# Gates, transposes and chunk states of a gated linear recurrence done between the blocks of its input projection

## The edit

The low parts of `win` move from GpSimd to VectorE, and its blocks lose the extra scaling on ScalarE. The blocks are reordered so that values come before queries. The gate arithmetic is cut into pieces of one or four heads that stand between the blocks on VectorE and ScalarE. The transposes of values stand behind blocks 23 to 25 and those of keys behind 25 to 27, the products of the chunk states behind 29 to 31, each copied out behind the next block. The arithmetic of the lower bound moves ahead, into the expert layer before. Scores, masks and the loop over the heads stay as they were. The diff, cut to its core:

```diff
-BY_POOL = {"wq0", "ua0", "wq1", "ua1", "win"}
+BY_POOL = {"wq0", "ua0", "wq1", "ua1"}
...
+            if k == 2:
+                split_lo(v, "win", 0, 1)
...
+                if L == 0 and b == 66:
+                    hg_lb_start_dve(v, cnt)
+                if L == 0 and b == 71:
+                    hg_lb_dve(v, cnt)
+            if L == 0:
+                split_lo(v, "win", 0, 0)
...
+        def hg_values_pe(pe, j):
+            pe.wait_ge(hg_ev, 16)
+            if j:
+                pe.wait_ge(hg_tvc, j)
+            hg_transpose_pe(pe, VT, 0, j, hg_tv)
+
+        def hg_keys_pe(pe, j):
+            pe.wait_ge(hg_m, 4)
+            if j:
+                pe.wait_ge(hg_tkc, j)
+            hg_transpose_pe(pe, KD, 2, j, hg_tk)
+
+        def hg_chunk_pe(pe, c):
+            pe.wait_ge(hg_tvc, 3)
+            pe.wait_ge(hg_tkc, 3)
+            if c >= 2:
+                pe.wait_ge(hg_S, c - 1)
+            j, r0 = c // 2, CH * (c % 2)
+            for h in range(HH):
+                mm = nc.tensor.matmul(ps[:, 2 * (c % 2) + h // 4, (h % 4) * P:(h % 4 + 1) * P],
+                                      ktok[j][r0:r0 + CH, h * P:(h + 1) * P], vtok[j][r0:r0 + CH, h * P:(h + 1) * P],
+                                      start=True, stop=True)
+            mm.then_inc(hg_kv, 1)
+
...
+            def between(b):
+                if b in (8, 9):
+                    heads_ = slice(4 * (b - 8), 4 * (b - 8) + 4)
+                    act.wait_ge(hg_f, 8 * (b - 7))
+                    nc.scalar.activation(h3(Bc)[:, heads_, :], h3(Bc)[:, heads_, :], ACT.Ln).then_inc(hg_log, 1)
+                elif b == 14:
+                    act.wait_ge(hg_cum, 8)
+                    nc.scalar.activation(QI, CU, ACT.Exp).then_inc(hg_e, 1)
+                elif b == 16:
+                    act.wait_ge(hg_d, 3)
+                    nc.scalar.activation(QM, D1, ACT.Exp).then_inc(hg_e, 1)
+                elif b == 17:
+                    nc.scalar.activation(KM, D1, ACT.Exp, scale=-1.0).then_inc(hg_e, 1)
+                elif b == 18:
+                    act.wait_ge(hg_d, 6)
+                    nc.scalar.activation(KD, Bc, ACT.Exp).then_inc(hg_e, 1)
+                elif b == 19:
+                    act.wait_ge(hg_ev, 16 + QUICK)
+                    nc.scalar.activation(h3(Q_)[:, 0:QUICK, :], h3(Q_)[:, 0:QUICK, :], ACT.Silu).then_inc(hg_e, 1)
+                elif 23 <= b < 26:
+                    hg_values_act(act, b - 23)
+                elif b >= 28:
+                    act.wait_ge(hg_tvc, 3)
+                    act.wait_ge(hg_tkc, 3)
+                    dst, k, src = ((vst, 0, vtok), (vst, 2, vtok), (kst, 0, ktok), (kst, 1, ktok))[b - 28]
+                    nc.scalar.activation(band(dst, k), src[2][0:TS, :], ACT.Copy, scale=SC).then_inc(hg_tvc, 1)
+
...
+        def hg_in_dve(v, cnt):
...
+            def gate(h):
+                v.wait_ge(hg_ev, h + 1)
+                f, k_ = h3(Bc)[:, h, :], h3(K_)[:, h, :]
+                vv.tensor_scalar(f, f, oml[:, h:h + 1], lb[:, h:h + 1], ALU.mult, ALU.add).then_inc(hg_f, 1)
+                cnt.add(vv.tensor_scalar(k_, k_, oml[:, h:h + 1], None, ALU.mult))
+                v.wait_ge(hg_f, 2 * h + 1)
+                vv.tensor_scalar(f, f, F_LEAST, None, ALU.max).then_inc(hg_f, 1)
+
+            def scan(h):
+                v.wait_ge(hg_log, h // 4 + 1)
+                vv.tensor_tensor_scan(h3(CU)[:, h, :], carry[:, :], h3(Bc)[:, h, :], 0.0, ALU.mult,
+                                      ALU.add).then_inc(hg_cum, 1)
...
+            def state(c):
+                kv = ps[:, 2 * (c % 2):2 * (c % 2) + 2, :].rearrange("p b (h v) -> p (b h) v", h=4)
+                v.wait_ge(hg_kv, c + 1)
+                if c == 0:
+                    vv.tensor_copy(sall[0], kv).then_inc(hg_S, 1)
+                else:
+                    v.wait_ge(hg_S, c)
+                    cnt.link(tt(sall[c], sall[c - 1], dec[:, :, c:c + 1].to_broadcast([P, HH, P]), ALU.mult))
+                    tt(sall[c], sall[c], kv, ALU.add).then_inc(hg_S, 1)
+
+            for b in range(32):
+                if b + 2 < 32:
+                    split_lo(v, "win", *divmod(b + 2, RING))
+                if 1 <= b < 9:
+                    gate(b - 1)
+                elif 10 <= b < 14:
+                    for h in (2 * (b - 10), 2 * (b - 10) + 1):
+                        scan(h)
+                elif b == 14:
+                    v.wait_ge(hg_cum, 8)
+                    from_middle(prompt(D1, 0), prompt(CU, 0))
+                elif b == 15:
+                    from_middle(prompt(D1, 1), prompt(CU, 1))
+                    from_middle(sample(D1), sample(CU))
+                elif b == 16:
+                    to_last(prompt(Bc, 0), prompt(CU, 0))
+                elif b == 17:
+                    to_last(prompt(Bc, 1), prompt(CU, 1))
+                    to_last(sample(Bc), sample(CU))
+                elif b == 18:
+                    v.wait_ge(hg_e, 1)
+                    cnt.add(vv.tensor_copy(dec[:, :, 0:NCH], h3(QI)[:, :, CH - 1:TP:CH]))
+                    cnt.link(vv.tensor_copy(dec[:, :, NCH:12], h3(QI)[:, :, TP + LS - 1:T:LS]))
+                elif b in (19, 20):
+                    v.wait_ge(hg_e, 3)
+                    times(KM, K_, b - 19)
+                elif b in (21, 22):
+                    v.wait_ge(hg_e, 4)
+                    times(KD, K_, b - 21)
+                elif b in (23, 24):
+                    v.wait_ge(hg_ev, 24)
+                    v.wait_ge(hg_e, 5)
+                    times(QI, Q_, b - 23)
+                elif 25 <= b < 28:
+                    keys_out(b - 25)
+                elif b in (28, 29):
+                    times(QM, Q_, b - 28)
+                elif b == 30:
+                    state(0)
+                    v.wait_ge(hg_m, 8)
+                    for j in range(3):
+                        vv.memset(pp[j], 0.0).then_inc(hg_z, 1)
+            state(1)
+            v.wait_ge(hg_tvc, 7)
+            for dst, k, src in ((vst, 1, vtok), (kst, 2, ktok)):
+                vv.scalar_tensor_tensor(out=band(dst, k), in0=src[2][0:TS, :], scalar=SC, in1=band(dst, 0),
+                                        op0=ALU.mult, op1=ALU.subtract).then_inc(hg_tkc, 1)
+            for c in range(2, NCH):
+                state(c)
+
...
         def hg_pe(pe):
             mm_, tr = nc.tensor.matmul, nc.tensor.transpose
             pe.wait_ge(hg_ev, 32)
-            pe.wait_ge(hg_m, 4)
-
-
-            for j, (t0, w) in enumerate(TILES):
-                if j:
...
-            split_pool(g, "win")
...
-        "win": c(np.concatenate([win[8:16], win[0:8], win[16:24], win[24:32]])),
+        "win": c(np.concatenate([win[8:16], win[16:24], win[0:8], win[24:32]])),
```

More of the change, by code:

```diff
@@ L1811, in peer_v_act, with peer_v_dve @@
             sample_gelu_act(act, L)
+            if L == 0:
+                hg_lb_act(act)
             per_block(act, f"v{L}", split, none, 17, following=["win"] if L == 0 else [])
-        def peer_v_dve(v, L):
+        def peer_v_dve(v, cnt, L):
             v.wait_ge(pmul[L], GROUPS)
@@ L1858, in h3 @@
             return a.rearrange("p (h t) -> p h t", h=HH)
-        Bc, K_, Q_, VT, GS, QM, QI, KM, KD, D1 = (unit(k) for k in range(10))
+        Bc, K_, D1, VT, GS, QM, QI, KM, KD, Q_ = (unit(k) for k in range(10))
         CU = bg(U * 10, U)
@@ L1887, in build @@
         lbr = sb("lbr", [P, 2, KC])
-        lb, oml = (small[:, 8 * k:8 * k + 8] for k in range(2))
-        lt = [small[:, 16 + 8 * k:24 + 8 * k] for k in range(4)]
+        lb, oml = (small[:, 200 + 8 * k:208 + 8 * k] for k in range(2))
+        lt = [small[:, 216 + 8 * k:224 + 8 * k] for k in range(4)]
         dec = small[:, 64:64 + 12 * HH].rearrange("p (h c) -> p h c", h=HH)
@@ L1954, in build, with hg_lb_start_dve @@
         N_MASK = 10
-        def hg_lb_dve(v, cnt):
+        def hg_lb_start_dve(v, cnt):
             vv = nc.vector
@@ L1962, in hg_lb_dve @@
             vv.tensor_tensor(lt[2], lbr[:, 1, :], lt[0], ALU.subtract).then_inc(hg_lbm, 1)
+        def hg_lb_dve(v, cnt):
+            vv = nc.vector
             v.wait_ge(hg_lbe, 2)
@@ L1979, in hg_lb_act, with hg_transpose_pe @@
                 nc.scalar.activation(lt[k], lt[k], ACT.Exp).then_inc(hg_lbe, 1)
-        def hg_in_pe(pe):
[L1982 to L1994, removed]
+        def hg_transpose_pe(pe, src, bank, j, done):
+            t0, w = TILES[j]
+            for h in range(HH):
+                mm = nc.tensor.transpose(ps[0:w, bank + h // 4, (h % 4) * P:(h % 4 + 1) * P],
+                                         h3(src)[:, h, t0:t0 + w], ident[:, :])
+            mm.then_inc(done, 1)
@@ new lines, in hg_in_pe, with after @@
+        def hg_in_pe(pe):
+            def after(i, k, first):
+                b = i * RING + k
+                if 23 <= b < 26:
+                    hg_values_pe(pe, b - 23)
+                if 25 <= b < 28:
+                    hg_keys_pe(pe, b - 25)
+                if b >= 29:
```

(86 more changed lines are left out.)

## The program it belongs to

```python
proj = h @ w_in                                # 1024 x 4096: q, gate, value, output gate
q = silu(q); logf = log(lb + (1-lb)*sigmoid(fz)); k = (1-lb)*sigmoid(-fz)
b = cumsum(logf)                               # within chunks of 64 tokens
scores = (q*exp(b-b_mid)) @ (k*exp(b_mid-b)).T # causal, o_intra = scores @ v
kv = (k*exp(b_last-b)).T @ v                   # one matrix per chunk
S = decay*S + kv; o_inter = (q*exp(b)) @ S     # over four chunks
out = (rmsnorm(o) * silu(g)) @ w_out
```

## Baseline

| what | before |
|---|---|
| time of the profiled execution | 2098.26 us |
| its span | 2096.5 us |
| TensorE busy | 1864.5 us (89%) |
| VectorE busy | 1685.0 us (80%) |
| ScalarE busy | 1289.7 us (62%) |
| GpSimd busy | 554.1 us (26%) |
| input projection, first block to last evacuation | about 1061 to 1180 us |
| transposes and their copies | 1180.2 to 1188 us |
| scores and chunk products | 1186.7 to 1200 us |
| loop over the heads and output projection | from 1202.7 us |

### Profiler output for the unedited kernel

The page is one execution under the profiler, slowest core; times in us unless marked ns, Lnnn a source line. Parts: engine busy times, 40 slices in busy tenths (PEclk is TensorE's granted clock), DMA queues, the critical chain, the costliest instruction groups (busy, mean ns, idle before and its releaser), DMA issues. The chain is left out here.

```text
span 2096.5 us, 48804 instructions
## 1 busy us (share of the span) xinstructions
PE 1864.5 (89%) x17644; PEld 1611.2 (77%) x17644; DVE 1685.0 (80%) x3251; ACT 1289.7 (62%) x2656; POOL 554.1 (26%) x460
## 2 busy tenths in 40 slices
PE   2354899899999999999988878989999999999998
PEld 1243677788889888888866656778898898888887
DVE  8998578878888788889843696797888897887996
ACT  7532588566565555555588575785566555555554
POOL 0783078200000022213157402790000001221230
PEclk7555999999999999999999859999999999999999
DMA  2000434555556588889854205455555566888994
GB/s 90 26 1 7 154 128 161 171 181 172 177 173 210 181 298 299 304 279 332 279 201 150 69 17 187 131 171 191 172 180 171 179 210 220 303 302 270 320 329 164
DMA packets 107550, 396.30 MB, mean 189 GB/s; under 512 B 12976, under 2 KB 12976, under 8 KB 107056
## 3 DMA queue, kind: packets, MB, share of 16 engines
q1 hardware_dynamic: 88416, 318.37, 44.0%
q0 software_dynamic: 19024, 76.59, 11.8%
HBM read 388.72 MB, written 6.19 MB: 188 GB/s over the span
## 5 line engine op out<-in xcount | busy, mean ns | idle before, releaser
L229 ACT ACTIVATE wsp<-ring 128x512 f16<-128x512 f32 x1200 | 749.9, 629 | 631.3 <-PE ps L292 604.5
L290 PE MATMUL ps<-hs,wsp 128*128 128x256 f16 (+1 forms) x2672 | 739.5, 277 | 42.1 <-POOL wsp L240 30.1
L292 PE MATMUL ps<-hs,wsp 128*128 128x256 f16 (+1 forms) x2672 | 739.3, 277 | 0.0
L291 PE MATMUL ps<-hs,wsp 128*128 128x256 f16 (+1 forms) x2672 | 739.2, 277 | 0.0
L290 PE MATMUL ps<-hT,wsp 128*128 128x256 f16 x2048 | 560.4, 274 | 6.3 <-DVE hT L1822 6.3
L292 PE MATMUL ps<-hT,wsp 128*128 128x256 f16 x2048 | 560.4, 274 | 0.0
L291 PE MATMUL ps<-hT,wsp 128*128 128x256 f16 x2048 | 560.3, 274 | 0.0
L242 DVE SCALAR_TENSOR_TENSOR wsp<-ring,wsp 128x512 f16<-128x512 f32 x560 | 374.4, 689 | 137.6 <-ACT wsp L229 135.8
L249 DVE SCALAR_TENSOR_TENSOR wsp<-ring,wsp 128x1024 f16<-128x1024 f32 x216 | 264.1, 1224 | 103.0 <-ACT wsp L229 98.8
L290 PEld LDWEIGHTS ps<-hs,wsp 128*128 128x128 f16 x2672 | 262.1, 98 | 91.7 <-POOL wsp L240 32.8
L240 POOL TENSOR_TENSOR wsp<-ring,wsp 128x512 f16<-128x512 f32 x208 | 272.2, 1328 | 159.3 <-ACT wsp L229 157.8
(11 more groups left out here) (303 smaller groups left out, 2083.8 us busy)
## 6 DMA issues: line engine op xcount, KB each, us to landing
ring<-in_v SPq DMA_DIRECT2D x256, 512.0 KB, 5.9
ring<-in_ub SPq DMA_DIRECT2D x216, 512.0 KB, 3.9
ring<-in_ua SPq DMA_DIRECT2D x40, 512.0 KB, 4.2
ring<-in_wq SPq DMA_DIRECT2D x32, 512.0 KB, 3.7
ring<-in_win SPq DMA_DIRECT2D x32, 512.0 KB, 3.7
ring<-in_glu SPq DMA_DIRECT2D x16, 512.0 KB, 3.7
big<-in_hgs POOLq DMA_DIRECT2D x1, 4096.0 KB, 13.2
ring<-in_wout SPq DMA_DIRECT2D x8, 512.0 KB, 4.4
```

The lines of the kernel that those rows point to most:

```text
L229: nc.scalar.activation(wsp[:, k % 2, 0, cols], ring[:, k, cols], ACT.Copy, scale=scale).then_inc(hi_ready, 1)
L290: nc.tensor.matmul(out, w_hi, hi, start=start, stop=False, **kw)
L291: nc.tensor.matmul(out, w_hi, lo, start=False, stop=False, **kw)
L292: return nc.tensor.matmul(out, w_lo, hi, start=False, stop=stop, **kw)
```

## On the chip

Run time went down by 1.2%.

The changed kernel takes 2069.84 us (median of four runs, 2069.10 to 2070.39), the kernel before 2097.73 us beside it (2091.96 to 2098.37). The ratio is 0.9882, with a 95% interval of 0.9871 to 0.9894: faster by 1.2%. Beside the later experiments the kernel before took 2093.01 us (ten runs, 2092.39 to 2096.47), against which the gain is 23.2 us, 1.1%.

What follows compares the result with a forecast made beforehand. The projection was taken as bound by TensorE only in parts, with 21 us of stalls; ending it 6 to 7 us earlier and gaining 10 to 12 behind it summed to about 18 us less, 2080 us, 8 in 10 between 2070 and 2092.

Steps and rivals of the forecast that it cites:

- 21 us of stalls: Projection, blocks 2 to 31: took 109 us against 88 at TensorE's pace; stalls behind ScalarE's long functions and GpSimd are removed.
- transposes and three of four chunk products: Added on TensorE between the projection's blocks, at an estimated cost of 10 us.
- 2 us would be won at the start: Start of the projection: first blocks start about 2 us earlier.
- 10 to 12 us would be won behind the projection: Between projection and head loop: the loop begins about 12.9 us after the projection's end instead of 23.
- the charge of 5 us: Projection: 5 us charged for blocks with two scans, which exceed a block's 2.94 us while Ln and Exp wait.
- a VectorE that would be nearly full: Projection: low parts, scans, products, gates, differences and copies fill VectorE for about 91 us in a stage of 98.
- The blocks with two scans: Projection: these blocks need 3.8 us on VectorE, more than a block's 2.94, and Ln and Exp wait on them.
- the 18 that were forecast: Whole kernel: the sum of the gains, about 18 us less, giving 2080 us.
- 6 to 7: Projection's end: it should come about 6 to 7 us earlier.
- The way to the other side: Projection: VectorE and ScalarE wait for each other, 3.9 us a block, ending 18 us later, about 2105 us; slower 0.05.

## Looking back

### Why the prediction was right, and where its sum was short

The main cause of the measured outcome is that TensorE no longer waits for low parts in the input projection, and two things did that in about equal parts. Without inserted work blocks 2 to 31 need 89.4 us (measured with the transposes and states put back behind), 108.8 before; 13.9 of these 19.4 us were idle time of TensorE, and 5.5 were matmuls made longer by a lower granted clock (0.95 on average before, 1.00 now). The kernel before with only the low parts moved to VectorE takes 98.6, so this move, together with the scaling that it spares ScalarE, is worth 10.2 us; cutting the gates into pieces and placing them between the blocks, in their new order, takes it on to 89.4, another 9.2. In TensorE's idle time alone the two shares are 7.8 and 6.1 us. From the other side: with everything changed but the low parts still on GpSimd the stretch takes 109.3 us, 10.5 us more than the change. What the scaling alone is worth was not tried.

In the kernel before, the two causes also met. Low parts on GpSimd with VectorE idle, beside its scans, and beside its whole products of 2304 columns (shortest, median and longest duration in ns, first and last start in us):

```profile
L240 POOL TENSOR_TENSOR wsp<-ring,wsp x3: 1157/1158/1160, 1080.1 to 1082.8; 128x512 f16<-128x512 f32 x3
L240 POOL TENSOR_TENSOR wsp<-ring,wsp x2: 1603/1604/1604, 1123.2 to 1124.7; 128x512 f16<-128x512 f32 x2
L240 POOL TENSOR_TENSOR wsp<-ring,wsp x2: 3462/3462/3463, 1155.9 to 1159.3; 128x512 f16<-128x512 f32 x2
```

Beside the products the two low parts of a block took 6.9 us, more than twice the 2.94 us that TensorE needs for it. The prediction did not name this collision.

- That 21 us of stalls lay in the projection, because it took 109 us and its blocks at TensorE's own pace 88, was right, and so was naming both ScalarE's whole-tensor functions and GpSimd as the sources; it left out the clock and that VectorE's whole products slowed GpSimd. All but 1.2 us went.
- That transposes and three of four chunk products would cost the projection an estimated 10 us was right: 9.4 us.
- That 2 us would be won at the start was right: 2.8 us. It takes two parts of the change: with the low parts on GpSimd again the start takes 19.7 us in place of 16.5, and with the low parts alone moved, the lower bound's arithmetic still standing before the projection, it takes 18.7 in place of 19.3.
- That 10 to 12 us would be won behind the projection was right: 10.0 us up to the loop over the heads and 2.4 us in it, which the low parts of the sample's tokens have left. Only 3.3 of these are a net gain of moving the transposes and states, since the projection pays 9.4.
- The step that failed is the charge of 5 us for a VectorE that would be nearly full, 91 us of 98. TensorE's waits for low parts and evacuations in the projection came to 0.7 us, and without inserted work the blocks took 1.2 us more than at TensorE's own pace. The gates, scans and products had been priced by their length in the kernel before, where GpSimd worked beside them. Without GpSimd a scan of 288 columns takes 0.74 us in place of 1.31 by the groups' means, a gate's multiply and add 0.42 in place of 0.75, the product of 2304 columns 2.55 in place of 3.27. In blocks 2 to 31 VectorE was busy 74.9 us of 98.8. The blocks with two scans, priced at 3.8 us, took 1.30 + 1.40 = 2.70 us and fitted into 2.94. The Trainium skill (SBUF — State Buffer, section "Who interferes with whom") states that a VectorE instruction with two SBUF inputs contends with a GpSimd instruction that reads SBUF; the traces agree, with 0.74 against 1.31 us for the scan.
- Another part of the shortfall, 3.5 us, is not the change's. In the trace before, TensorE's granted clock was 0.66 on average in 710 to 720 us, in code that the change does not touch; in the trace after it was 1.00 there. Gains measured in the touched stretch are 2.8 + 10.0 + 10.0 + 2.4 = 25.2 us against the 18 that were forecast; against ten later runs of the kernel before (2093.01 us) the whole gain is 23.2 us.
- The forecast's own sum is short as well: 21 us of stalls less 10 and 5, with 2 us at the start, make 8 us at the projection's end, where it says 6 to 7; with the 10 to 12 behind it that gives 18 to 20 us, and 18 is the low end.
- The way to the other side, in which VectorE and ScalarE wait for each other in every block at 3.9 us, did not come about: the low part of a block took 1.3 us, and the piece behind it at most 1.6, together within 2.94.

### What to carry to other kernels

Take the price of a VectorE instruction from a stretch in which GpSimd is idle when the change will idle it, and from one in which it works when it will work; here a scan took 1.31 us in the one and 0.74 in the other. Ask also what VectorE does to GpSimd when GpSimd's work is on TensorE's path: its low part went from 1.16 to 3.46 us beside whole products. A stall that is charged to one engine can have two causes that each hold part of it, so undo each alone before saying which one mattered. Work moved into a stage that TensorE fills lengthens that stage by the time that it keeps TensorE busy: moving the transposes and chunk products cost the projection 9.4 us and saved 12.7 behind it, and only the difference counts.

### What the runs showed of the hardware

- GpSimd at work lengthened VectorE's instructions on SBUF operands by very different amounts: with GpSimd kept busy nearly without gaps the low part of 512 columns took 1.62 us (0.69 alone), the low part of the activations, 288 columns, 1.45 (0.45), and the multiply-add with scalars from SBUF 1.30 (0.42). The addition that reads PSUM and SBUF kept its 0.41 us, and the maximum with a constant on 288 columns its 0.30.
- GpSimd paid as well: in the kernel before, its low part of 512 columns took 1.16 us where VectorE was idle, 1.60 beside VectorE's scans and 3.46 beside its products of 2304 columns.
- The same code ran at a granted clock of 0.66 on average (0.50, the level of 1.2 GHz, in 711 to 716 us) in one execution and of 1.00 in another, in the slice behind the same wait of 3.2 us, which put about 3.5 us between two executions. What decides it was not tried.
